# Stick-breaking attention with a softplus buffer per head parity, VectorE rounding, and moved fillers

### Which function is being tuned?

```python
z = jnp.einsum('bhqd,bhkd->bhqk', qi, k).astype(jnp.float32) * scale
strict = key_pos[None, :] < q_pos[:, None]
log_1m = jnp.where(strict, jax.nn.log_sigmoid(-z), 0.0)        # = -softplus(z)
tail = lax.cumsum(log_1m, axis=3, reverse=True) - log_1m
a = jnp.where(strict, jnp.exp(jax.nn.log_sigmoid(z) + tail), 0.0)
return jnp.einsum('bhqk,bhkd->bhqd', a.astype(v.dtype), v)
```

### Which lines change?

Log and softplus share a buffer, one for each head parity. VectorE rounds softplus's high part (`soft_split`), in place of ScalarE's `soften`. The fillers are dealt out anew, `fill_b` is cut in two around the second head's values, the splits of the merge weights move from the end of a pair to behind `fill_a`'s eviction, and the last pair's values and the first gate change banks. The core of the diff:

```diff
-    log_in = sb("log_in", [P, ZW], F32, "t", 0)
-    soft = sb("soft", [P, ZW], F32, "t", 5 * KB)
-    soft_lo = sb("soft_lo", [P, ZW], F32R, "t", 5 * KB)
+    soft = [sb(f"soft{b}", [P, ZW], F32, "t", 5 * b * KB) for b in range(2)]
+    soft_lo = [sb(f"soft_lo{b}", [P, ZW], F32R, "t", 5 * b * KB) for b in range(2)]
...
-    GATE_BANK = ((6, 2), (0, 1), (4, 5))
+    GATE_BANK = ((6, 7), (0, 1), (4, 5))
+
+    def value_bank(m):
+        return bank(7 if m < HEADS - 2 else m - 4)
...
             def logarithm(n):
                 act.wait_ge(z_ps, n + 1)
-                if n > 0:
-                    act.wait_ge(z_soft, n)
-                act.activation(log_in[:, :], scores(n), ACT.Abs).then_inc(act_c, 1)
+                buf = soft[n % 2]
+                act.activation(buf[:, :], scores(n), ACT.Abs).then_inc(act_c, 1)
                 act.wait_ge(act_c, 2 * n + 1)
-                act.activation(log_in[:, :], log_in[:, :], ACT.Exp, scale=-1.0).then_inc(act_c, 1)
+                act.activation(buf[:, :], buf[:, :], ACT.Exp, scale=-1.0).then_inc(act_c, 1)
                 act.wait_ge(act_c, 2 * n + 2)
-                act.activation(log_in[:, :], log_in[:, :], ACT.Ln, bias=1.0).then_inc(z_ln, 1)
-
-            def soften(n):
-                act.wait_ge(z_soft, n + 1)
-                act.activation(soft_hi[:, :], soft[:, :], ACT.Copy).then_inc(soft_h, 1)
+                act.activation(buf[:, :], buf[:, :], ACT.Ln, bias=1.0).then_inc(z_ln, 1)
...
                 weigh(a)
-                soften(b)
                 if p == 0:
-                    qk_hi(5, 6)
+                    v_hi_part(2, 6)
                 if p == 1:
                     qk_hi(6, 6)
+                    split_hi(act, K(C_MERGE))
                 if p == 2:
                     v_hi_part(3, 6)
+                    split_hi(act, K(C_MERGE + 1))
                 weigh(b)
                 value_x(a)
                 if p < HEADS // 2 - 1:
                     logarithm(a + 2)
                 value_x(b)
-                if p < HEADS // 2 - 1:
-                    soften(a + 2)
-                value_hi(a)
-                value_hi(b)
                 if p == 0:
-                    v_hi_part(2, 6)
+                    qk_hi(5, 6)
                 if p == 1:
                     qk_hi(7, 6)
                 if p < HEADS // 2 - 1:
                     logarithm(b + 2)
-                if p == 1:
-                    split_hi(act, K(C_MERGE))
-                if p == 2:
-                    split_hi(act, K(C_MERGE + 1))
+                value_hi(a)
+                value_hi(b)
...
-            def proj(b, wh, wl, o0, step):
-                for k in range(KD):
+            def proj(b, wh, wl, o0, step, k0=0, k1=KD):
+                for k in range(k0, k1):
...
-                if m >= 1:
+                if 1 <= m < HEADS - 2:
                     pe.wait_ge(av_sum, m)
...
+            CUT = 2
             def fill_a(p):
                 if p == 0:
                     pe.wait_ge(qk_l, 5)
-                    project_qk(5, 6)
+                    project_v(2, 6)
                 if p == 1:
-                    pe.wait_ge(v_l, 3)
+                    pe.wait_ge(qk_l, 6)
                     project_qk(6, 6)
                 if p == 2:
                     pe.wait_ge(qk_l, 8)
                     project_v(3, 6)
                 if p == 3:
-                    pe.wait_ge(a_exp, HEADS - 1)
-                    gate_part(0, KD // 2)
-
-            def fill_b(p):
+                    pe.wait_ge(av_sum, HEADS - 2)
+                    gate_half(0, 1, 0, None, 0, 5)
+
+            def fill_b(p, k0, k1):
                 if p == 0:
-                    pe.wait_ge(qk_l, 6)
-                    project_v(2, 6)
+                    pe.wait_ge(v_l, 3)
+                    project_qk(5, 6, k0, k1)
                 if p == 1:
                     pe.wait_ge(qk_l, 7)
-                    project_qk(7, 6)
+                    project_qk(7, 6, k0, k1)
                 if p == 2:
                     pe.wait_ge(v_l, 4)
-                    gate_half(0, 0, 0, None)
+                    gate_half(0, 0, 0, None, k0, k1)
             for p in range(HEADS // 2):
                 tails(2 * p)
@@ -1376,10 +1358,12 @@
                 values(2 * p)
                 if p < HEADS // 2 - 1:
                     scores_pair(p + 1)
+                    fill_b(p, 0, CUT)
                 else:
-                    gate_part(KD // 2, KD).then_inc(chunk_used, 1)
+                    gate_half(0, 1, 0, None, 5, KD).then_inc(chunk_used, 1)
                 values(2 * p + 1)
-                fill_b(p)
+                if p < HEADS // 2 - 1:
+                    fill_b(p, CUT, KD)
...
             def softplus(n):
                 dve.wait_ge(z_ln, n + 1)
-                if n >= 1:
+                dve.scalar_tensor_tensor(soft[n % 2][:, :], bank(3 * (n % 2), 3)[:, 0:ZW], 0.0, soft[n % 2][:, :],
+                                         ALU.max, ALU.add).then_inc(z_soft, 1)
+
+            def soft_split(n):
+                dve.wait_ge(z_soft, n + 1)
+                if n > 0:
                     dve.wait_ge(tail_ps, n)
-                dve.scalar_tensor_tensor(soft[:, :], bank(3 * (n % 2), 3)[:, 0:ZW], 0.0, log_in[:, :],
-                                         ALU.max, ALU.add).then_inc(z_soft, 1)
-
-            def soft_low(n):
+                dve.tensor_copy(soft_hi[:, :], soft[n % 2][:, :]).then_inc(soft_h, 1)
                 dve.wait_ge(soft_h, n + 1)
-                dve.tensor_tensor(soft_lo[:, :], soft[:, :], soft_hi[:, :].bitcast(F32), ALU.subtract).then_inc(soft_l, 1)
+                dve.tensor_tensor(soft_lo[n % 2][:, :], soft[n % 2][:, :], soft_hi[:, :].bitcast(F32),
+                                  ALU.subtract).then_inc(soft_l, 1)
...
-            soft_low(0)
+            soft_split(0)
             split_lo(dve, K(C_V[1]))
             cross_o(1)
             qk_lo(4, 6)
+            softplus(1)
             for p in range(HEADS // 2):
                 a, b = 2 * p, 2 * p + 1
-                softplus(b)
+                soft_split(b)
                 weight_hi(a)
-                soft_low(b)
                 weight_lo(a)
                 if p == 0:
-                    qk_lo(5, 6)
+                    v_lo_part(2, 6)
                 if p == 1:
                     qk_lo(6, 6)
+                    split_lo(dve, K(C_MERGE))
                 if p == 2:
                     v_lo_part(3, 6)
+                    split_lo(dve, K(C_MERGE + 1))
+                weight_hi(b)
                 value_sum(a)
-                weight_hi(b)
                 weight_lo(b)
                 if p == HEADS // 2 - 1:
                     dve.sem_inc(b_used, 3)
                 if p < HEADS // 2 - 1:
                     softplus(a + 2)
+                    soft_split(a + 2)
                 value_sum(b)
+                if p == 0:
+                    qk_lo(5, 6)
+                if p == 1:
+                    qk_lo(7, 6)
                 if p < HEADS // 2 - 1:
-                    soft_low(a + 2)
+                    softplus(b + 2)
                 value_lo(a)
                 value_lo(b)
-                if p == 0:
-                    v_lo_part(2, 6)
-                if p == 1:
-                    qk_lo(7, 6)
-                if p == 1:
-                    split_lo(dve, K(C_MERGE))
-                if p == 2:
-                    split_lo(dve, K(C_MERGE + 1))
```

More of the change, by code:

```diff
@@ L869, in value_x @@
                 act.wait_ge(av_ps, m + 1)
-                act.activation(sbT_f[head_rows(m % 2), m // 2, :], bank(7)[head_rows(1 - m % 2), :],
+                act.activation(sbT_f[head_rows(m % 2), m // 2, :], value_bank(m)[head_rows(1 - m % 2), :],
                                ACT.Copy).then_inc(av_x, 1)
@@ L932, in _ @@
             cross_x(1)
-            soften(0)
             split_hi(act, K(C_V[1]))
@@ L974, in _ @@
                         after(act, K(C_MERGE + i, dp, PER_DP))
[L975 to L979, removed]
+                        act.activation(sig[:, i, :, :], gate_pair(i), ACT.Sigmoid).then_inc(g_sig, 1)
                 act.wait_ge(mg_ready, dp + 1)
@@ L1203, in cross_out, with project_qk @@
                 ins.then_inc(xo_ps, 1)
-            def project_qk(n, b):
+            def project_qk(n, b, k0=0, k1=KD):
                 wh, wl = chunk(K(C_PAIR[n // 2]))
-                proj(b, wh, wl, 1024 * (n % 2), P).then_inc(chunk_used if n % 2 else q_ps, 1)
+                ins = proj(b, wh, wl, 1024 * (n % 2), P, k0, k1)
+                if k1 == KD:
+                    ins.then_inc(chunk_used if n % 2 else q_ps, 1)
             def project_v(i, b):
@@ L1277, in tails @@
                                   skip_group_check=True)
-                        ins = pe.matmul(zz[:, o:o + w], lhs[:, :], soft_lo[:, j:j + w], start=False,
+                        ins = pe.matmul(zz[:, o:o + w], lhs[:, :], soft_lo[n % 2][:, j:j + w], start=False,
```

(11 more changed lines are left out.)

### What does the profiler show before the change?

One profiled execution on the slowest core, in us unless ns is written; L12 is line 12 of the kernel. 1 busy time (PEld: TensorE's weight loads), 2 busy tenths in 40 slices (PEclk: granted clock), 3 DMA queues, 4 the chain that ended last, 5 costly groups with the idle time before them and its releaser, 6 DMA issues.

```text
span 758.5 us, 9936 instructions
## 1 busy us (share of the span) xinstructions
PE 699.3 (92%) x3547; PEld 583.3 (77%) x3547; DVE 514.1 (68%) x563; ACT 413.8 (55%) x428; POOL 109.6 (14%) x112
## 2 busy tenths in 40 slices
PE   4999999979799999999999989999999999999920
PEld 3898888878688888888888948888888888888810
DVE  5878755665534326071544588999999999999927
ACT  6726675675442323131233337777777778777712
POOL 5000000000000000000000130333433443331120
PEclk9999999998899999999999999999999999999975
DMA  8552330000042232233476369999999999999444
GB/s 282 170 167 56 111 111 1 1 28 2 15 149 87 83 111 79 87 97 125 165 264 236 122 217 393 394 388 370 367 375 369 366 376 366 385 366 375 181 170 189
DMA packets 85169, 155.47 MB, mean 205 GB/s; under 512 B 6229, under 2 KB 37071, under 8 KB 84628
## 3 DMA queue, kind: packets, MB, share of 16 engines
q1 hardware_dynamic: 78452, 137.39, 51.2%
q0 software_dynamic: 6688, 17.69, 6.2%
HBM read 150.64 MB, written 12.58 MB: 215 GB/s over the span
## 4 chain that ended last, share of the span: by engine, by line
PE 83%; DVE 6%; ACT 5%; issue 3%; DMA 2%; POOL 1%; POOLq 0%; DVEq 0%; ACTq 0%
PE ps L481 24%; PE ps L482 24%; PE ps L483 24%; PE ps L1536 2%; PE ps L1276 1%; PE ps L1278 1%; DVE soft L1826 1%; PE ps L1593 1%; PE ps L1462 1%; PE ps L1562 1%; PE ps L1490 1%; DMA y_rows<-ye,y_col 1%; ACT log_in L911 1%; ACT log_in L909 1%; ACT soft_hi L917 1%
## 5 line engine op out<-in xcount | busy, mean ns | idle before, releaser
L454 DVE TENSOR_TENSOR ring_lo<-raw_a,ring_hi 128x2048 fp32r<-128x2048 f32 (+2 forms) x58 | 115.5, 1995 | 103.6 <-ACT ring_hi L448 103.6
L454 DVE TENSOR_TENSOR ring_lo<-raw,ring_hi 128x2048 fp32r<-128x2048 f32 x71 | 161.4, 2289 | 12.3 <-ACT ring_hi L448 11.0
L448 ACT ACTIVATE ring_hi<-raw 128x2048 fp32r<-128x2048 f32 x71 | 136.2, 1920 | 19.8 <-PE ps L483 19.8
L481 PE MATMUL ps<-hT_hi,ring_hi 128*128 128x512 f32 x288 | 114.3, 397 | 5.3 <-ACT attn L923 3.4
L448 ACT ACTIVATE ring_hi<-raw_a 128x2048 fp32r<-128x2048 f32 (+2 forms) x58 | 97.4, 1680 | 32.3 <-PE ps L483 32.3
L483 PE MATMUL ps<-hT_hi,ring_lo 128*128 128x512 f32 x288 | 113.1, 393 | 0.0
L482 PE MATMUL ps<-hT_lo,ring_hi 128*128 128x512 f32 x288 | 113.1, 393 | 0.0
L481 PE MATMUL ps<-ring_hi,xT_hi 128*128 128x512 f32 x240 | 94.8, 395 | 1.8 <-DVE xT_lo L2039 1.8
L483 PE MATMUL ps<-ring_hi,xT_lo 128*128 128x512 f32 x240 | 93.8, 391 | 0.0
L482 PE MATMUL ps<-ring_lo,xT_hi 128*128 128x512 f32 x240 | 93.7, 390 | 0.0
L481 PEld LDWEIGHTS ps<-hT_hi,ring_hi 128*128 128x128 f32 x288 | 54.6, 190 | 17.8 <-ACT attn L923 3.6
(11 more groups left out here) (347 smaller groups left out, 1230.4 us busy)
## 6 DMA issues: line engine op xcount, KB each, us to landing
raw<-in_w_down SPq DMA_DIRECT2D x25, 1024.0 KB
raw<-in_w_gate SPq DMA_DIRECT2D x47, 512.0 KB
raw<-in_w_up SPq DMA_DIRECT2D x47, 512.0 KB
raw_a<-in_w_in SPq DMA_DIRECT2D x15, 1024.0 KB
raw_a<-in_w_gate SPq DMA_DIRECT2D x17, 512.0 KB
raw_a<-in_w_up SPq DMA_DIRECT2D x17, 512.0 KB
raw_a<-in_w_down SPq DMA_DIRECT2D x7, 1024.0 KB
raw_a<-in_w_in SPq DMA_DIRECT2D x10, 512.0 KB, 7.5
```

Source lines behind the costliest of these rows:

```text
L448: act.activation(ring_hi[:, c[0] % SPLIT, 0:width], buf[:, 0:width], ACT.Copy).then_inc(hi_ready, 1)
L454: dve.tensor_tensor(ring_lo[:, s, 0:width], buf[:, 0:width], ring_hi[:, s, 0:width].bitcast(F32), ALU.subtract).then_inc(lo_ready, 1)
L481: pe.matmul(out_ap, l_hi, r_hi, start=start, stop=False, skip_group_check=True)
```

### How long did it take before?

| what | before |
|---|---|
| median of 3 runs | 760.4 us (759.59 to 760.98) |
| the profiled execution's own time | 760.23 us |
| its span in the trace | 758.5 us |
| mean granted clock of TensorE | 0.972 |
| busy share: TensorE, VectorE, ScalarE | 92%, 68%, 55% |
| start of the first logarithm pass (Abs) of heads 2, 4, 6 | 125.98, 150.06, 180.26 us |
| start of the gates behind the last values | 209.95 us |

### What was predicted before the run?

The prediction took TensorE to set the time from the first head to the gates. Gains of 5.8 us in the pair from head 4 and 3.8 in the last sum to 9.6, giving 751 us, range 747.5 to 756.

### Did it help?

The edit saved 1.6% of the run time.

| | before | after |
|---|---|---|
| median of 4 runs | 760.69 us (759.59 to 761.23) | 747.55 us (746.62 to 751.61) |
| ratio after / before | | 0.9837, 95% interval 0.9803 to 0.987 |
| the profiled execution's own time | 760.23 us | 748.02 us |
| its span | 758.5 us | 746.3 us |
| mean granted clock | 0.972 | 0.978 |

The change saved 13.1 us. Up to head 2 the traces are level; the saving arises between there and the gates. From here on that stretch is cut into three: "heads 2, 3" from head 2's Abs to head 4's, "heads 4, 5" from there to head 6's, "heads 6, 7" from there to the first gate matmul behind the last values.

What follows compares the result with a forecast made beforehand.

Steps and rivals of the forecast that it cites:

- Both long waits come from in-order queues: TensorE's waits for softplus's low part (3.6 us) and head 6's exponential (3.4 us) come from in-order queues, behind a weight split.
- Some 2.7 us more is lost to the clock behind each wait, 5.4 us in two: After each TensorE stall the granted clock falls to 0.50 for about 5.4 us, losing some 2.7 us more each time.
- The splits move to where both engines wait anyway: Weight splits go behind the filler projection, where VectorE and ScalarE wait anyway, with softplus ahead of them; no separate size.
- The pair from 125.98 us stays near 24 us, the next falls to about 24.4: By Abs starts, heads 2 to 4 stay near 24 us; heads 4 to 6 fall from 30.2 to about 24.4, gaining 5.8.
- The last pair falls to about 25.9 us, as a wait of some 2 us before head 7's tails stays: From head 6's Abs to the gates, 29.7 us falls to about 25.9, gaining 3.8; some 2 us of wait stays.
- Rounding costs 0.82 us on VectorE: Rounding softplus's high part takes 0.82 us on VectorE, by the cast of the same shape, against 1.28 on ScalarE.
- The way to slower, the values' low parts ahead of the rounding: Low parts delay odd tails of three later pairs over 3 us; three clock falls, not two; about 766 us; slower 0.06.
- The later stages keep TensorE full, so the gain reaches the end: Behind the gates TensorE stays full, so the 9.6 us gained before them should reach the kernel's end.

### Why was the prediction right in direction and cause, and 3.5 us short?

The prediction said 751 us (747.5 to 756), a gain of 9.6 us; measured were 747.55 us, at the very edge of that range, and 13.1 us. The main cause of the gain is the order of the odd heads' work in the queues of VectorE and ScalarE. Before, a weight split that nothing needed yet stood in both queues: 2.3 us of it in VectorE's, ahead of the softplus of heads 5 and 7, and 1.9 us in ScalarE's, ahead of head 6's exponential. TensorE waited 3.6 us for head 5's softplus and 3.4 us for head 6's exponential, and behind each wait it ran at half clock. Moving the two splits alone in the kernel before gave 752.8 us from 760.3. Putting the splits and softplus back into their old order in the changed kernel, all its other parts kept, gave 762.5 us beside 760.55 for the kernel before: no gain in the whole time, and in the attention stage 1.9 us of 13.6.

Point by point, where a head's tails are TensorE's matmuls that sum its softplus, and the attention stage ends with the start of the gates:

- *Both long waits come from in-order queues: right for the first, and for 2.1 of the 3.4 us of the second.* After the change softplus of head 5 starts 0.03 us after its logarithm instead of 4.05, and the longest wait of TensorE in the stage fell from 3.6 to 0.9 us. For the second wait the prediction named the split ahead of head 7's softplus. That softplus was 4.15 us late, but TensorE didn't wait for it, as it had begun its filler projection late. It waited for head 6's exponential, which stood on ScalarE behind head 7's logarithm and the split's other half. With the splits alone moved, 1.65 of these 3.44 us were left; with the old bank alone put back in the changed kernel, 1.33, about the length of the exponential itself (1.24 us). That part went with the new banks, not with the order.
- *Some 2.7 us more is lost to the clock behind each wait, 5.4 us in two: right.* The saving from head 2 to the gates, 13.7 us, is 7.8 us of waits and 5.9 us of TensorE's busy time, 72.05 us before and 66.18 after. Of the latter, 5.5 us lie between head 4 and the gates, where the granted clock rose from 0.89 and 0.88 to 1.00.
- *The splits move to where both engines wait anyway: right for ScalarE, nearly for VectorE.* Behind the moved split ScalarE still idled 0.71 and 0.34 us before the odd head's exponential. On VectorE the second split ended 0.8 us after head 5's exponential (171.47 against 170.66 us), but TensorE didn't wait for that head's weights.
- *The pair from 125.98 us stays near 24 us, the next falls to about 24.4: right to 0.7 us.* The stretches between the starts of the logarithms of heads 2, 4 and 6 took 23.76 and 23.73 us.
- *The last pair falls to about 25.9 us, as a wait of some 2 us before head 7's tails stays: wrong, and the term that was mis-sized.* It took 22.63 us, and that wait measured nothing instead of some 2 us. The prediction gives no row for the 2 us. What the runs show is that head 7's chain starts earlier than that of the other odd heads. Head 5's logarithm queues behind the eviction of the filler and started 7.46 us after head 4's. In the last pair the filler is half a gate, which ScalarE doesn't evict there, and with the rounding gone from ScalarE and the values' high parts moved behind it, head 7's logarithm came 4.49 us after head 6's, against 7.87 before. With the rounding put back on ScalarE alone, this distance was 6.59 us, head 7's tails waited 0.99 us, and the last pair took 24.32 us; with the old banks alone put back, it took 24.15. From head 2 to the gates the rounding was worth 2.0 us, the banks 1.5, the cut filler 0.9, and of the first two 1.7 and 1.5 us lie in the last pair.
- *Rounding costs 0.82 us on VectorE: right,* 0.83 measured, 1.28 on ScalarE. The Trainium skill, VectorE: DVE Perf Modes, section "The perf-mode tier table", says that a float32 copy within SBUF runs at twice the rate of an operation with two tensors; the trace comes near it, with 0.83 us for the cast and 1.49 for the subtraction, both of 128x1280.
- *The way to slower, the values' low parts ahead of the rounding:* they did stand there, for 1.39 us, and it came to nothing. TensorE waited 0.25 us for head 3's tails and not at all for heads 5 and 7, because its own work up to there was as long.
- *The later stages keep TensorE full, so the gain reaches the end: nearly.* The first gate came 13.6 us earlier, the end of the profiled execution 12.2, as the part behind the gates' start took 1.4 us longer. In that execution the clock fell once more, near 406 us, where before it didn't.

The parts are not additive. By the medians, moving the splits alone saved 7.5 us; the changed kernel without that move also saved 7.5, since it has softplus ahead of the split; both together saved 13.1 (by the intervals of the ratios, each some 2 us more or less).

### What carries over to other kernels?

Where a tuned pipeline stalls now and then, look at what stands in front of the late instruction in its own engine's queue, not only at the releaser that the trace names: here it was a weight split of 1.9 and 2.3 us in two queues, with microseconds to spare. Work that isn't due belongs behind the work that is, and where two queues and a buffer make up one chain, put each change back alone and then the whole order, for single moves overlap. When a delay is carried over from one round of a loop to its last, check which instructions the last round really has.

### What did the runs show of the hardware?

TensorE's clock fell behind shorter waits than in the kernel before. With the splits alone moved, the 1.65 us wait that ended at 186.83 us was followed by a granted clock of 0.57 from 188 to 192 us, although TensorE was busy all that time. With the splits put back in the changed kernel, waits of 2.46 and 1.81 us were followed by 0.79 (172 to 176 us) and 0.80 (196 to 200 us). Behind waits of 1.33 us, with the old banks or the rounding on ScalarE put back alone, it stayed at 1.00. The Trainium skill, Advanced Engine Details and Errata, section "Clock Domains", says that the array's clock is gated to 1.2 GHz when idle; the trace agrees in that these falls came behind waits, to 0.50 after those of 3.4 and 3.6 us, and the lower level (1.2 GHz) went on while TensorE was busy again.

A fall came without any wait, too. Two windows of the changed kernel's profiled execution, in the stage of the router:

```profile
404.00:408.00 4.00, 4.00 (x29) 3.99 (x29) 1.50 (x6) 0.36 (x3) 0.25 (x1) 0.77 0.35 135
408.00:412.00 4.00, 4.00 (x16) 3.19 (x15) 2.20 (x10) 0.49 (x1) 0.00 (x0) 0.81 0.00 0
```

By the profile TensorE is busy throughout and in the 4 us ahead, with products 20 columns wide and transposes up to 407 us, so no idle time shows ahead of this fall. The kernel before kept 1.00 in the same work:

```profile
417.00:421.00 4.00, 4.00 (x36) 3.96 (x36) 1.26 (x7) 1.13 (x4) 0.53 (x1) 1.00 0.33 131
421.00:425.00 4.00, 4.00 (x25) 3.14 (x24) 2.50 (x11) 0.39 (x1) 0.00 (x0) 1.00 0.02 4
```

By estimate the 8 us of the changed kernel lost about 1.7 us (4 us x 0.23 + 4 us x 0.19). The fall belongs to neither kernel: of the eight profiled executions of this case, six show a clock below 1.00 between 400 and 430 us, the lowest 0.66 from 410 to 420 us with the splits alone moved, and two show 1.00 throughout, the kernel before and the changed kernel with the splits put back. The four runs of the changed kernel, 746.62 to 751.61 us, had mean clocks of 0.980 to 0.973 in the same order, so a good part of their spread goes with the clock. Why it falls there in some executions and not in others stays open.
